# Two norms in a fused two-block transformer kernel: who writes the closing rows' high and low parts, and who sums the input's squares

## The chip, the cores and the metric

One core of one Trainium2 chip runs the whole program as one launch. The metric is the device time of that core in microseconds (us), the median of three runs. The program has PE (TensorE), ACT (ScalarE), DVE (VectorE), POOL (GpSimd) and SP (the queue that issues the weight loads) working beside each other, joined by semaphores.

## The reference, cut to what matters

Two transformer-like blocks follow each other, on 256 tokens of width 2048, in float32. The change touches two norms:

```
def first_block(x, ...):
    h = rms_norm(x, norm_mix_g)         # the input norm
    u = h @ w_in
    ...
    h = rms_norm(x, norm_ffn_g)
    x = x + square(relu(h @ ffn_w1)) @ ffn_w2
    return rms_norm(x, final_norm_g)    # the first block's closing norm
def second_block(x, ...):
    h = rms_norm_2(x, attn_norm_g)      # follows at once: a second norm of the same rows
    proj = h @ w_in_2 + b_in_2
```

`rms_norm(x, g)` is `x / sqrt(mean(x*x) + eps) * g` over the 2048 channels of a token.

## The kernel before, in words

**Layout.** `x` stands in SBUF as 16 tiles of 128 channels by 256 tokens (`KT` = 16, `T` = 256). Two neighbouring tiles are a pair (512 columns); `pair(x, v)` is pair v of 8. Every large product is one *phase*: for each *unit* v (two output tiles, 256 output channels) it runs over *chunks* of four channel tiles, four chunks to a unit in the phases of interest. A chunk of weights is 128x1024 float32 (512 KB).

**Precision.** A product is made of three matmuls in the type fp32r: high weight by high activation, high by low, low by high. So each chunk must be split: ACT writes `hi` (a copy that rounds, line 370), DVE writes `lo = raw - hi` (line 487), and PE then runs 24 matmuls (lines 664 to 666). Activations are split likewise into `a[:, kt, 0, :]` (high) and `a[:, kt, 1, :]` (low). The scale of a norm is not applied to the activations but to the products: the activations carry only the gain, and DVE multiplies by `rstd` when it empties a PSUM bank.

**Order.** A ring of four slots holds raw, hi and lo. SP loads chunk n when `lo` of chunk n-4 is written (line 316). ACT writes `hi` when the slot's raw has landed and PE has used the slot. Each engine takes its work in program order. In step v, ACT does the four `hi` of unit v and then the *finish* of unit v-1 (`act_finish`); DVE does the four `lo` of unit v and then the *evacuation* of unit v-1 (`evacuate`: here line 510, `x = acc + x`); POOL does what is left of the unit (`pool_finish`). Across a phase's border the last unit of the old phase is finished in step 0 of the new phase. PE has two PSUM banks for units, and chunk k of unit 0 of a phase that reads what the old phase writes waits for the pairs 2k and 2k+1.

**The input norm** (function `mixers`). The kind "emit" makes the split of `x * norm_mix_g` while `x` arrives in four DMAs: ACT writes the high pairs (`emit_high`, line 379), DVE the low ones (`emit_low`, line 391), and POOL sums the squares (`emit_sum`, lines 408 to 413): it squares pairs 0 to 3 itself and adds pairs 4 to 7, squared by ACT (line 383). PE adds the two remaining tiles over the channels by two matmuls against a matrix of ones (`sum_squares`, line 681), put between chunks 1 and 2 of unit 1 of the first phase `rwkv_in`. ACT takes the root (line 339), DVE the reciprocal (line 472), and the first bank can be emptied.

**The closing rows.** The last quarter of the first block's second feed-forward product (phase `ffn2`, eight units, kind "resid" with `gsq`) gives the rows `x`; the next phase `in_a` reads them split, with the gain `gg = final1_g * norm2_g`. Per unit: DVE adds (line 510); ACT writes `th = x*gg` (line 434), `tq2 = (x*final1_g)^2` (line 438), `tq = x^2` (line 439), and copies `th` into the high part (line 442); POOL adds `tq` into `sq` (line 611), `tq2` into `sq2` (line 613) and writes the low part `th - high` (line 618), on whose semaphore `s_pool` PE waits. After unit 0 of `in_a`, `sum_squares` adds `sq` and `sq2` by matmuls (lines 681, 684).

Of the kernel before, what the change touches and what calls it, by code (L numbers as in the profile page):

```python
# [25 lines left out]
P = 128  # L26
T = 256
# [90 lines left out]
class Phase:  # L118
# [22 lines left out]
    lead: bool = False  # L141
    gsq: str = ""
    double: object = None
    base: object = None
# [4 lines left out]
class Kind:  # L149
# [12 lines left out]
    "rwkv": Kind(1, 1), "z": Kind(0, 0, 1), "conv": Kind(3, 1, 1), "acc": Kind(),  # L162
    "resid": Kind(0, 0, 1, 1, 1), "emit": Kind(), "sumsq": Kind(0, 0, 1, 1),
    "relu2": Kind(0, 1, 1, 1), "gate": Kind(2, 1, 1), "val": Kind(0, 1, 1, 1),
# [23 lines left out]
class Stream:  # L188


    def __init__(self, nc, stack, dram):
# [5 lines left out]
        def sem(name):  # L197
            return stack.enter_context(nc.semaphore(name))
# [31 lines left out]
        self.s_ehigh = sem("emitted_high")  # L230
        self.s_elow = sem("emitted_low")
        self.s_esq = sem("emitted_squares")
        self.s_esum = sem("emitted_sum")
        self.s_elink = sem("pool_link_e")
        self.s_first = sem("first_norm_steps")
# [118 lines left out]
    def act_split(self, eng, ph, v, j, emit=None, squares=None):  # L354
        for k in range(ph.nc):
            if squares and k < 2:
                for pv in (4 + 2 * k, 5 + 2 * k):
                    self.emit_square(eng, squares, pv)
            if emit:
                for pv in (2 * k, 2 * k + 1):  # L360
                    self.emit_high(eng, emit, pv)
            self.act_chunk(eng, ph, v, j, k)
# [19 lines left out]
    def emit_square(self, eng, ph, pv):  # L382
        eng.activation(self.square_slot(pv), pair(self.x, pv), ACT.Square).then_inc(self.s_esq, 1)

    def square_slot(self, pv):
        return (self.th[:, 0], self.th[:, 1], self.ta[:], self.tq[:])[pv % 4]

    def emit_low(self, eng, ph, pv):
# [4 lines left out]
        ins.then_inc(self.s_elow, 1)  # L393

    def emit_sum(self, eng, ph, spare):
        e = ph.base["emits"]
        links = [e * 10]

        def link(ins):
            links[0] += 1  # L400
            ins.then_inc(self.s_elink, 1)
            eng.wait_ge(self.s_elink, links[0])
        at_least(eng, self.s_sum, ph.base["norm"])
        for pv in range(4):
            if ph.src:
                ph.src(eng, pv)
            xp = pair(self.x, pv)
            link(eng.tensor_tensor(spare[:] if pv else self.sq[:], xp, xp, ALU.mult))
            if pv:
                link(eng.tensor_tensor(self.sq[:], self.sq[:], spare[:], ALU.add))  # L410
        for pv in range(4, 8):
            eng.wait_ge(self.s_esq, e * 4 + pv - 3)
            ins = eng.tensor_tensor(self.sq[:], self.sq[:], self.square_slot(pv), ALU.add)
            if pv < 7:
                link(ins)
        ins.then_inc(self.s_esum, 1)
        eng.wait_ge(self.s_esum, e + 1)

    def act_finish(self, eng, ph, v, s):
# [7 lines left out]
        done = self.s_fin  # L427
        if kind in ("resid", "sumsq"):
            at_least(eng, self.s_pool, v + b["pool"])
            if kind == "sumsq":  # L430
                eng.activation(self.tq[:], pair(self.x, v), ACT.Square).then_inc(done, 1)
                return
            for t in range(2):
                ins = eng.activation(self.th[:, s, t, :], tile(self.x, v * 2 + t), ACT.Copy,
                                     scale=self.gain(ph.g, v * 2 + t))
            ins.then_inc(self.s_alink, 1)
            for t in range(2 if ph.gsq else 0):
                eng.activation(self.tq2[:, t, :], tile(self.x, v * 2 + t), ACT.Square, scale=self.par(ph.gsq, v * 2 + t))
            eng.activation(self.tq[:], pair(self.x, v), ACT.Square)
            eng.wait_ge(self.s_alink, v + (b["alink"] + 1))  # L440
# [49 lines left out]
    def evacuate(self, eng, ph, v, s):  # L490
# [14 lines left out]

        if kind in ("resid", "acc", "sumsq"):
            xp = pair(self.x, v)
            if isinstance(v, int) and v < 2 and ph.x_after:
                eng.wait_ge(self.s_fin, ph.x_after)
            eng.tensor_tensor(xp, got, xp, ALU.add).then_inc(self.s_free, 1)  # L510
            return
        if kind == "plain":
# [78 lines left out]


    def pool(self, eng, phs):
        for ph in phs:
            if ph.k.pool:
                def step(v, j, ph=ph):
                    self.pool_finish(eng, ph, v, (ph.base["u"] + j) % 2)
                self.loop(eng, ph, step)

    def pool_finish(self, eng, ph, v, s):  # L600
        b = ph.base
        eng.wait_ge(self.s_fin, v + (b["fin"] + 1))
        if ph.kind in ("resid", "sumsq"):
            if isinstance(v, int) and v == 0:
                at_least(eng, self.s_sum, b["norm"])
                ins = eng.tensor_copy(self.sq[:], self.tq[:])
                if ph.gsq:
                    eng.tensor_copy(self.sq2[:], self.tq2[:])
            else:
                at_least(eng, self.s_pool, v + b["pool"])  # L610
                ins = eng.tensor_tensor(self.sq[:], self.sq[:], self.tq[:], ALU.add)
                if ph.gsq:
                    eng.tensor_tensor(self.sq2[:], self.sq2[:], self.tq2[:], ALU.add)
            if ph.kind == "sumsq":
                ins.then_inc(self.s_pool, 1)
                return
# [15 lines left out]
    def unit(self, eng, ph, v, j, beside=None):  # L632
# [5 lines left out]
        for k in range(ph.nc):  # L638
# [5 lines left out]
            if isinstance(v, int) and v == 0 and ph.after:  # L644
                if self.emitted(ph):
                    eng.wait_ge(self.s_elow, ph.after.base["emits"] * KT // 2 + 2 * (k + 1))
                else:
                    eng.wait_ge(self.s_pool, ph.after.base["pool"] + 2 * (k + 1))
# [22 lines left out]
    def sum_squares(self, eng, ph):  # L671

        if self.emitted(ph):
            if ph.x_ready:
                ph.x_ready(eng)
            eng.wait_ge(self.s_esum, ph.after.base["emits"] + 1)
        else:
            eng.wait_ge(self.s_pool, ph.base["pool"])
        at_least(eng, self.s_root, ph.norm - 1)
# [1671 lines left out]
def feed_forwards(nc, dram, s, a1, out_dram, states):  # L2351
    with ExitStack() as st:
# [18 lines left out]
        for q in range(4):  # L2371
# [4 lines left out]
            else:  # L2376
                down = s.phase("ffn2", "ffn2", 8, 4, 2, a1, "resid", out=s.a0, w0=32 * q, after=up, g=s.gg[:],
                               gsq="final1_g")
# [140 lines left out]
def mixers(nc, dram, s, s_load, s_prm, s_const, s_zero):  # L2519

    with ExitStack() as st:
# [3 lines left out]
        with ExitStack() as rg:  # L2525
            s.ring(rg, "_in")
            spare = alloc(nc, rg, "spare_in", [P, 2, T])

            def loaded(eng, pv):
                if pv % 2 == 0:  # L2530
                    eng.wait_ge(s_load[pv // 2], 16)
            emit = s.phase("emit", "", KT // 2, 0, 2, None, "emit", out=s.a0, g="norm_mix_g", src=loaded)
            rw = s.phase("rwkv_in", "w_in", RWKV_TILES // 2, 4, 2, s.a0, "rwkv", out=u, after=emit,
# [5 lines left out]
            with nc.Block() as block:  # L2539
# [15 lines left out]
                @block.scalar  # L2555
                def _(eng):
                    eng.wait_ge(s_prm, 16)
                    s.act(eng, phs, emit=emit)

                @block.vector  # L2560
                def _(eng):
# [3 lines left out]
                    s.dve(eng, phs, emit=emit)  # L2565

                @block.gpsimd
                def _(eng):
                    s.emit_sum(eng, emit, spare)

# [128 lines left out]
```

## Time and profile before

| what | us |
|---|---|
| median of three runs | 3022.34 (3020.24 to 3022.94) |
| the profiled execution's own time | 3016.13 |
| its span in the trace | 3014.4 |
| PE busy | 2844.4 (94% of the span) |
| DVE busy | 1842.2 (61%) |
| ACT busy | 1240.3 (41%) |
| POOL busy | 534.3 (18%) |

The busy times are shares of the whole span; PE is the engine that is nearly always at work. The profile shows a start time from the span's start for every instruction, and for an idle time what ended it. A float32 matmul leaves two records of PE, an fp32r one leaves one.

### The profile page before, as it was taken

The numbers are of one execution on the slowest core, as the hardware profiler recorded it, in microseconds if no ns is written. First come the engines' busy times: TensorE is split into PE (matmuls) and PEld (weight loads), VectorE is DVE, ScalarE is ACT, GpSimd is POOL, SyncE is SP. The second block draws the span as 40 slices with busy tenths as digits, with TensorE's granted clock in tenths as the row PEclk, the third lists the DMA queues.
The fourth block names the chain that finished last, engine by engine and source line by source line (L and its number), as shares of the span: only waits on it lengthen the run. The fifth ranks groups of instructions, "written<-read, shape, count | busy, mean of one in ns | idle before, by whom it ended". The sixth has DMA issues, their size and how long they took to land. (4 is left out here: it accounts for less than half of the span.)

```text
span 3014.4 us, 60669 instructions
## 1 busy us (share of the span) xinstructions
PE 2844.4 (94%) x24170; PEld 2787.3 (92%) x24170; DVE 1842.2 (61%) x2092; ACT 1240.3 (41%) x1492; POOL 534.3 (18%) x592
## 2 busy tenths in 40 slices
PE   7999687789999899999999989999999999999997
PEld 7998586589998899999999989998999999999997
DVE  7657744656443565555555566799657655755665
ACT  4344211344333454343444453543454443443343
POOL 1000120248000324910173140000121000010011
PEclk9999788899999999999999999999999999999999
DMA  6553000355552556576566755554555665566564
GB/s 230 193 192 119 15 1 1 134 167 174 188 189 70 192 189 195 189 236 196 188 200 192 232 169 176 200 179 169 173 197 182 199 194 187 191 199 197 189 194 142
DMA packets 138262, 513.90 MB, mean 170 GB/s; under 512 B 15344, under 2 KB 15600, under 8 KB 136816
## 3 DMA queue, kind: packets, MB, share of 16 engines
q1 hardware_dynamic: 138096, 511.58, 51.6%
q8 instruction: 117, 1.92, 0.3%
q14 instruction: 49, 0.40, 0.0%
HBM read 503.12 MB, written 8.40 MB: 170 GB/s over the span
## 5 line engine op out<-in xcount | busy, mean ns | idle before, releaser
L664 PE MATMUL acc<-a,hi 128*128 128x256 f32 x5504 | 1528.1, 278 | 31.1 <-DVE lo L487 20.9
L665 PE MATMUL acc<-a,hi 128*128 128x256 f32 x5504 | 1521.9, 277 | 0.0
L666 PE MATMUL acc<-a,lo 128*128 128x256 f32 x5504 | 1521.9, 277 | 0.0
L487 DVE TENSOR_TENSOR lo<-raw,hi 128x1024 fp32r<-128x1024 f32 x704 | 920.7, 1326 | 685.9 <-ACT hi L370 684.1
L664 PEld LDWEIGHTS acc<-a,hi 128*128 128x128 f32 x5504 | 1035.8, 188 | 36.4 <-issue 29.2
L665 PEld LDWEIGHTS acc<-a,hi 128*128 128x128 f32 x5504 | 1035.9, 188 | 0.8 <-issue 0.5
L666 PEld LDWEIGHTS acc<-a,lo 128*128 128x128 f32 x5504 | 1035.7, 188 | 0.0
L370 ACT ACTIVATE hi<-raw 128x1024 fp32r<-128x1024 f32 x704 | 732.1, 1056 | 636.6 <-PE acc L666 616.8
L618 POOL TENSOR_TENSOR a<-th,a 128x512 f32 (+1 forms) x88 | 137.6, 1564 | 1381.9 <-ACT a L442 1381.8
L487 DVE TENSOR_TENSOR lo_x<-raw_x,hi_x 128x1024 fp32r<-128x1024 f32 x128 | 176.2, 1386 | 166.6 <-ACT hi_x L370 166.3
L664 PE MATMUL acc<-a,hi_x 128*128 128x256 f32 x768 | 215.7, 281 | 30.5 <-DVE lo_x L487 30.3
L664 PE MATMUL acc<-a,hi_in 128*128 128x256 f32 x768 | 213.5, 278 | 17.4 <-DVE lo_in L487 17.4
L370 ACT ACTIVATE hi_x<-raw_x 128x1024 fp32r<-128x1024 f32 x128 | 134.8, 1059 | 194.6 <-PE acc L666 120.5
L665 PE MATMUL acc<-a,hi_x 128*128 128x256 f32 x768 | 214.7, 280 | 0.0
L666 PE MATMUL acc<-a,lo_x 128*128 128x256 f32 x768 | 214.5, 279 | 0.0
L665 PE MATMUL acc<-a,hi_in 128*128 128x256 f32 x768 | 212.7, 277 | 0.0
L666 PE MATMUL acc<-a,lo_in 128*128 128x256 f32 x768 | 212.7, 277 | 0.0
L664 PEld LDWEIGHTS acc<-a,hi_x 128*128 128x128 f32 x768 | 147.0, 191 | 31.5 <-issue 23.6
L487 DVE TENSOR_TENSOR lo_in<-raw_in,hi_in 128x1024 fp32r<-128x1024 f32 x96 | 117.0, 1233 | 78.1 <-ACT hi_in L370 78.1
L664 PEld LDWEIGHTS acc<-a,hi_in 128*128 128x128 f32 x768 | 145.0, 189 | 18.0 <-DVE lo_in L487 18.0
L370 ACT ACTIVATE hi_in<-raw_in 128x1024 fp32r<-128x1024 f32 x96 | 100.6, 1058 | 117.4 <-PE acc L666 105.2
L665 PEld LDWEIGHTS acc<-a,hi_x 128*128 128x128 f32 x768 | 147.0, 191 | 0.1
(496 smaller groups left out, 2977.8 us busy)
## 6 DMA issues: line engine op xcount, KB each, us to landing
raw<-in_ffn SPq DMA_DIRECT2D x256, 512.0 KB, 4.1
raw_in<-in_w_in SPq DMA_DIRECT2D x96, 512.0 KB, 3.5
raw<-in_w_in SPq DMA_DIRECT2D x92, 512.0 KB, 3.3
raw<-in_up_gate SPq DMA_DIRECT2D x88, 512.0 KB, 3.7
raw<-in_up_val SPq DMA_DIRECT2D x88, 512.0 KB, 4.2
raw<-in_down SPq DMA_DIRECT2D x88, 512.0 KB, 4.1
raw_x<-in_w_out SPq DMA_DIRECT2D x32, 512.0 KB, 4.3
raw_x<-in_wq SPq DMA_DIRECT2D x32, 512.0 KB, 3.3
```

The source lines that it names most:

```text
L370: eng.activation(self.hi[:, slot, :], self.raw[:, slot, :], ACT.Copy).then_inc(self.s_hi, 1)
L487: eng.tensor_tensor(self.lo[:, slot, :], self.raw[:, slot, :], self.hi[:, slot, :].bitcast(F32), ALU.subtract).then_inc(self.s_lo, 1)
L618: eng.tensor_tensor(out[:, :, 1, :], self.th[:, s], out[:, :, 0, :].bitcast(F32), ALU.subtract).then_inc(self.s_pool, 1)
L664: eng.matmul(out, self.hi[:, slot, cols], a[:, 0, :], start=opens, stop=False)
L665: eng.matmul(out, self.hi[:, slot, cols], a[:, 1, :], start=False, stop=False)
L666: ins = eng.matmul(out, self.lo[:, slot, cols], a[:, 0, :], start=False, stop=closes)
```

## The change

In the closing rows ("gained", a new kind for the last ffn2 phase), ACT writes `x*gg` into the high part directly, so `th` and the copy are gone; it does so before it waits for POOL; then it writes the two squares. DVE writes the low part with two SCALAR_TENSOR_TENSOR per pair (`x*gg - high`), one unit late: right after the addition of unit v it writes the low part of unit v-1, and after the last unit both. POOL only adds the squares. PE's chunk k waits for `s_glow`, the DVE's semaphore.

In the input norm, ACT squares all eight pairs, in steps of three, three and two ahead of the first three chunks of unit 1, into the tiles 32 to 47 of `u`, which are free then. POOL does nothing. PE sums them by sixteen matmuls against the ones, at the same place between chunks 1 and 2 of unit 1. ACT also starts with a copy of one column, after DVE's clearing of the pads.

```diff
 def act_split(...):
     for k in range(ph.nc):
-            if squares and k < 2:
-                for pv in (4 + 2 * k, 5 + 2 * k):
-                    self.emit_square(eng, squares, pv)
+            for pv in range(3 * k, min(3 * k + 3, KT // 2)) if squares else ():
+                self.emit_square(eng, squares, pv)
...
 def emit_square(self, eng, ph, pv):
-        eng.activation(self.square_slot(pv), pair(self.x, pv), ACT.Square).then_inc(self.s_esq, 1)
+        eng.activation(pair(ph.squares, pv), pair(self.x, pv), ACT.Square).then_inc(self.s_esq, 1)
...
-    def emit_sum(self, eng, ph, spare):
...
-        for pv in range(4):
...
-            link(eng.tensor_tensor(spare[:] if pv else self.sq[:], xp, xp, ALU.mult))
-            if pv:
-                link(eng.tensor_tensor(self.sq[:], self.sq[:], spare[:], ALU.add))
-        for pv in range(4, 8):
-            eng.wait_ge(self.s_esq, e * 4 + pv - 3)
-            ins = eng.tensor_tensor(self.sq[:], self.sq[:], self.square_slot(pv), ALU.add)
...
 def act_finish(self, eng, ph, v, s):
+            if ph.gsq:
+                out = pair(ph.out, v, ph.t0)
+                for t in range(2):
+                    ins = eng.activation(out[:, t, 0, :], tile(self.x, v * 2 + t), ACT.Copy,
+                                         scale=self.gain(ph.g, v * 2 + t))
+                ins.then_inc(self.s_ghigh, 1)
+                at_least(eng, self.s_pool, v + b["pool"])
+                for t in range(2):
+                    eng.activation(self.tq2[:, t, :], tile(self.x, v * 2 + t), ACT.Square,
+                                   scale=self.par(ph.gsq, v * 2 + t))
+                eng.activation(self.tq[:], pair(self.x, v), ACT.Square).then_inc(done, 1)
+                return
...
 def evacuate(self, eng, ph, v, s):
             eng.tensor_tensor(xp, got, xp, ALU.add).then_inc(self.s_free, 1)
+            if ph.gsq:
+                if not (isinstance(v, int) and v == 0):
+                    self.gained_low(eng, ph, v - 1)
+                if isinstance(v, int) and v == ph.units - 1:
+                    self.gained_low(eng, ph, v)
...
+    def gained_low(self, eng, ph, v):
+        eng.wait_ge(self.s_ghigh, v + 1)
+        out = pair(ph.out, v, ph.t0)
+        for t in range(2):
+            ins = eng.scalar_tensor_tensor(out=out[:, t, 1, :], in0=tile(self.x, v * 2 + t),
+                                           scalar=self.gain(ph.g, v * 2 + t), in1=out[:, t, 0, :].bitcast(F32),
+                                           op0=ALU.mult, op1=ALU.subtract)
+        ins.then_inc(self.s_glow, 1)
...
 def pool_finish(self, eng, ph, v, s):
-            if ph.kind == "sumsq":
+            if ph.kind == "sumsq" or ph.gsq:
                 ins.then_inc(self.s_pool, 1)
                 return
...
 def unit(self, eng, ph, v, j, beside=None):
+                elif ph.after.gsq:
+                    eng.wait_ge(self.s_glow, 2 * (k + 1))
...
 def sum_squares(self, eng, ph):
-            eng.wait_ge(self.s_esum, ph.after.base["emits"] + 1)
...
+            eng.wait_ge(self.s_esq, (ph.after.base["emits"] + 1) * KT // 2)
+            at_least(eng, self.s_root, ph.norm - 1)
+            for kt in range(KT):
+                ins = eng.matmul(self.work[:, 3, 0:T], self.const("ones"), ph.after.squares[:, kt, :],
+                                 start=kt == 0, stop=kt == KT - 1)
+            ins.then_inc(self.s_sum, 1)
+            return
...
 def mixers(...):
+                           squares=u[:, 2 * KT:3 * KT, :])
...
                 @block.scalar
                 def _(eng):
+                    eng.wait_ge(s_zero, 1)
+                    eng.activation(s.eps[:, 2:3], s.eps[:, 0:1], ACT.Copy)
                     eng.wait_ge(s_prm, 16)
...
-                @block.gpsimd
-                def _(eng):
-                    s.emit_sum(eng, emit, spare)
```

## Rows read from the trace of the kernel before

**Rows 1.** Waits inside the whole span: us in total, times, longest.
```profile
PE acc L664 <- POOL a L618: 8.0, 4, 6.4
```
**Rows 2.** Timeline of PE, first block: start us, us, what, idle before.
```profile
15.04 0.58 PE L664 MATMUL acc<-a,hi_in 128*128 128x256 f32 x1 [15.04 <-DVE lo_in L487]
...
27.37 0.39 PE L664 MATMUL acc<-a,hi_in 128*128 128x256 f32 x1 [1.77 <-DVE lo_in L487]
```
**Rows 3.** Timeline of DVE, 0 to 70 us.
```profile
7.56 5.21 DVE L391 SCALAR_TENSOR_TENSOR a<-x,prm,a 128x256 fp32r<-128x256 f32 x4 [5.55 <-ACT a L379]
12.69 2.29 DVE L487 TENSOR_TENSOR lo_in<-raw_in,hi_in 128x1024 fp32r<-128x1024 f32 x1
14.90 1.66 DVE L391 SCALAR_TENSOR_TENSOR a<-x,prm,a 128x256 fp32r<-128x256 f32 x4
16.49 1.21 DVE L487 TENSOR_TENSOR lo_in<-raw_in,hi_in 128x1024 fp32r<-128x1024 f32 x1
```
**Rows 4.** Timeline of ACT, 0 to 70 us.
```profile
5.22 1.28 ACT L379 ACT_TABLE_LOAD   x1 [5.22 <-DMA x<-in_x]
6.52 1.70 ACT L379 ACTIVATE a<-x,prm 128x256 fp32r<-128x256 f32 x4
...
15.76 1.04 ACT L370 ACTIVATE hi_in<-raw_in 128x1024 fp32r<-128x1024 f32 x1
16.71 1.14 ACT L383 ACTIVATE th_in<-x 128x512 f32<-128x512 f32 x2
```
**Rows 5.** Timeline of SP's queue, 0 to 70 us: when loads are issued.
```profile
1.65 0.42 SPq L317 DMA_DIRECT2D raw_in<-in_w_in  x1
...
5.62 0.44 SPq L2548 DMA_DIRECT2D consts<-in_consts  x1
```
**Rows 6.** DMA issues in three stretches, from 1.65, 5.62 and 15.01 us: KB, us to landing.
```profile
raw_in<-in_w_in SPq DMA_DIRECT2D x1, 512.0 KB, 5.6
...
consts<-in_consts SPq DMA_DIRECT2D x1, 1280.0 KB, 12.7
...
raw_in<-in_w_in SPq DMA_DIRECT2D x1, 512.0 KB, 4.5
```
**Rows 7.** Timeline of PE: the first block's two sum matmuls and the next chunk.
```profile
35.65 1.02 PE L681 MATMUL work<-sq,consts 128*128 128x256 f32 x4
...
36.32 0.47 PE L664 MATMUL acc<-a,hi_in 128*128 128x256 f32 x1
```
**Rows 8.** Timeline of PE at 2002 us: a train of float32 matmuls, two records each.
```profile
2002.39 0.59 PE L2249 MATMUL acc<-s_xr,s_tab 128*128 128x256 f32 x2
2002.82 0.59 PE L2249 MATMUL acc<-ub,s_tab 128*128 128x256 f32 x2
```
**Rows 9.** Windows at the border: us; busy PE, PEld, DVE, ACT, POOL; PEclk, DMA, GB/s.
```profile
1792.56:1798.98 6.42, 0.00 (x0) 0.03 (x1) 5.00 (x3) 3.28 (x4) 5.82 (x4) 0.84 0.34 121
1798.98:1804.01 5.03, 5.03 (x25) 5.03 (x26) 0.94 (x1) 0.00 (x0) 1.06 (x2) 0.53 0.65 201
```
**Rows 10.** Waits of PE, 1755 to 1792 us.
```profile
PE acc L664 <- DVE lo L487: 0.9, 2, 0.6
PE acc L664 <- issue: 0.6, 1, 0.6
```
**Rows 11.** Timeline of DVE in the last closing unit, 1762 to 1840 us.
```profile
1782.54 7.08 DVE L487 TENSOR_TENSOR lo<-raw,hi 128x1024 fp32r<-128x1024 f32 x4 [4.05 <-ACT hi L370]
1789.54 0.68 DVE L510 TENSOR_TENSOR x<-acc,x 128x512 f32<-128x512 f32 x1
```
**Rows 12.** Timeline of ACT in the last closing unit.
```profile
1790.25 0.91 ACT L434 ACTIVATE th<-x,gains 128x256 f32<-128x256 f32 x2 [4.98 <-DVE x L510]
...
1792.39 0.61 ACT L442 ACTIVATE a<-th 128x512 fp32r<-128x512 f32 x1
```
**Rows 13.** Timeline of POOL in the last closing unit.
```profile
1793.16 1.27 POOL L611 TENSOR_TENSOR sq<-sq,tq 128x512 f32<-128x512 f32 x1 [5.76 <-ACT a L442]
1794.38 2.25 POOL L613 TENSOR_TENSOR sq<-sq,tq 128x512 f32<-128x512 f32 x1
1796.59 2.24 POOL L618 TENSOR_TENSOR a<-th,a 128x512 f32 x1
```

More of the change, by code:

```diff
@@ L142 @@
     gsq: str = ""
+    squares: object = None
     double: object = None
@@ L162 @@
     "rwkv": Kind(1, 1), "z": Kind(0, 0, 1), "conv": Kind(3, 1, 1), "acc": Kind(),
-    "resid": Kind(0, 0, 1, 1, 1), "emit": Kind(), "sumsq": Kind(0, 0, 1, 1),
+    "resid": Kind(0, 0, 1, 1, 1), "gained": Kind(0, 0, 1, 1), "emit": Kind(), "sumsq": Kind(0, 0, 1, 1),
     "relu2": Kind(0, 1, 1, 1), "gate": Kind(2, 1, 1), "val": Kind(0, 1, 1, 1),
@@ L231, in __init__ @@
         self.s_elow = sem("emitted_low")
+        self.s_ghigh = sem("gained_high")
+        self.s_glow = sem("gained_low")
         self.s_esq = sem("emitted_squares")
-        self.s_esum = sem("emitted_sum")
-        self.s_elink = sem("pool_link_e")
         self.s_first = sem("first_norm_steps")
@@ L393, in emit_low @@
         ins.then_inc(self.s_elow, 1)
-    def emit_sum(self, eng, ph, spare):
[L396 to L403, printed above, removed]
-        for pv in range(4):
-            if ph.src:
-                ph.src(eng, pv)
-            xp = pair(self.x, pv)
-            link(eng.tensor_tensor(spare[:] if pv else self.sq[:], xp, xp, ALU.mult))
-            if pv:
-                link(eng.tensor_tensor(self.sq[:], self.sq[:], spare[:], ALU.add))
-        for pv in range(4, 8):
-            eng.wait_ge(self.s_esq, e * 4 + pv - 3)
-            ins = eng.tensor_tensor(self.sq[:], self.sq[:], self.square_slot(pv), ALU.add)
[L414 to L417, printed above, removed]
     def act_finish(self, eng, ph, v, s):
@@ L427, in act_finish @@
         done = self.s_fin
-        if kind in ("resid", "sumsq"):
-            at_least(eng, self.s_pool, v + b["pool"])
+        if kind in ("resid", "gained", "sumsq"):
             if kind == "sumsq":
+                at_least(eng, self.s_pool, v + b["pool"])
                 eng.activation(self.tq[:], pair(self.x, v), ACT.Square).then_inc(done, 1)
                 return
+            if ph.gsq:
[4 more added lines that the diff above has]
+                ins.then_inc(self.s_ghigh, 1)
+                at_least(eng, self.s_pool, v + b["pool"])
+                for t in range(2):
[3 more added lines that the diff above has]
+                return
+            at_least(eng, self.s_pool, v + b["pool"])
             for t in range(2):
@@ L436, in act_finish @@
             ins.then_inc(self.s_alink, 1)
-            for t in range(2 if ph.gsq else 0):
-                eng.activation(self.tq2[:, t, :], tile(self.x, v * 2 + t), ACT.Square, scale=self.par(ph.gsq, v * 2 + t))
             eng.activation(self.tq[:], pair(self.x, v), ACT.Square)
@@ L504, in link @@
             eng.wait_ge(self.s_link, v * k.links + (b["links"] + steps[0]))
-        if kind in ("resid", "acc", "sumsq"):
+        if kind in ("resid", "gained", "acc", "sumsq"):
             xp = pair(self.x, v)
@@ L602, in pool_finish @@
         eng.wait_ge(self.s_fin, v + (b["fin"] + 1))
-        if ph.kind in ("resid", "sumsq"):
+        if ph.kind in ("resid", "gained", "sumsq"):
             if isinstance(v, int) and v == 0:
@@ L607, in pool_finish @@
                 if ph.gsq:
-                    eng.tensor_copy(self.sq2[:], self.tq2[:])
+                    ins = eng.tensor_copy(self.sq2[:], self.tq2[:])
             else:
@@ L612, in pool_finish @@
                 if ph.gsq:
-                    eng.tensor_tensor(self.sq2[:], self.sq2[:], self.tq2[:], ALU.add)
-            if ph.kind == "sumsq":
+                    ins = eng.tensor_tensor(self.sq2[:], self.sq2[:], self.tq2[:], ALU.add)
+            if ph.kind == "sumsq" or ph.gsq:
                 ins.then_inc(self.s_pool, 1)
@@ L675, in sum_squares @@
                 ph.x_ready(eng)
-            eng.wait_ge(self.s_esum, ph.after.base["emits"] + 1)
-        else:
-            eng.wait_ge(self.s_pool, ph.base["pool"])
+            eng.wait_ge(self.s_esq, (ph.after.base["emits"] + 1) * KT // 2)
[5 more added lines that the diff above has]
+            return
+        eng.wait_ge(self.s_pool, ph.base["pool"])
         at_least(eng, self.s_root, ph.norm - 1)
@@ L2376, in feed_forwards @@
             else:
-                down = s.phase("ffn2", "ffn2", 8, 4, 2, a1, "resid", out=s.a0, w0=32 * q, after=up, g=s.gg[:],
+                down = s.phase("ffn2", "ffn2", 8, 4, 2, a1, "gained", out=s.a0, w0=32 * q, after=up, g=s.gg[:],
                                gsq="final1_g")
@@ L2526, in mixers @@
             s.ring(rg, "_in")
-            spare = alloc(nc, rg, "spare_in", [P, 2, T])
             def loaded(eng, pv):
@@ L2531, in loaded @@
                     eng.wait_ge(s_load[pv // 2], 16)
-            emit = s.phase("emit", "", KT // 2, 0, 2, None, "emit", out=s.a0, g="norm_mix_g", src=loaded)
+            emit = s.phase("emit", "", KT // 2, 0, 2, None, "emit", out=s.a0, g="norm_mix_g", src=loaded,
+                           squares=u[:, 2 * KT:3 * KT, :])
             rw = s.phase("rwkv_in", "w_in", RWKV_TILES // 2, 4, 2, s.a0, "rwkv", out=u, after=emit,
```

2 lines of the change are left out of this document (removed).

## The prediction

> **What bounds the kernel now.** I read the page first: PE is busy 94% of the span, so time can be won only where PE stands still or where its clock is low. The waits of PE then name the places. Of four waits for POOL's low part, one takes 6.4 of 8.0 us [rows 1]: it is at the border between the closing rows and `in_a`. The first block's timeline shows the other large one: PE does nothing until 15.04, and later waits 1.77 us more for a `lo` [rows 2]. The windows at the border show what the stall brings behind it: 6.42 us idle, and then a chunk of 24 matmuls that takes 5.03 us at a granted clock of 0.53, the 1.2 GHz level [rows 9]. The other chunks run at the 2.4 GHz level: three of them fill 27.37 to 35.65, 8.28 us for 72 matmuls with one restart, so about 2.72 each [rows 2, 7]. The low clock thus costs 5.03 - 2.72 = 2.31 us more. Ahead of the border PE loses 1.5 us in three short stalls [rows 10].
>
> **The border, part by part.** The last unit's chain is: DVE adds at 1789.54; ACT starts `th` at 1790.25, ends `tq` as the copy begins, at 1792.4, and copies until 1793.00; POOL then works 1.27 + 2.25 + 2.24 us, one after the other, and ends at 1798.83, when PE goes on [rows 9, 11 to 13]. After the change PE's chunk 3 needs only the addition, ACT's two copies (0.91, the row of `th`) and DVE's pair. A pair of SCALAR_TENSOR_TENSOR takes half of 1.66 = 0.83 us where POOL is still, half of 5.21 = 2.6 where it works [rows 3]. POOL is still here, because its sums start behind `tq`; I take 0.83. DVE first does unit 6's pair, 1790.22 to 1791.05, then waits for the high part (1791.16) and ends unit 7's at 1792.0. PE went idle at 1792.56 [rows 9]. So even with the addition at its old time the wait of 6.42 us is gone, and with no idle time the 2.31 us of low clock. What is late next is `s_pool`, for which the sum matmuls behind chunk 3 wait: `tq` is ready at 1792.4 and POOL's two sums (1.27 + 2.25) end at 1796.0, while chunk 3 would end at 1792.56 + 2.72 = 1795.3: 0.7 us of waiting. But the addition itself comes earlier, by the next paragraph, and then I cost this wait at nothing.
>
> **The units before it.** In these units the engines turn in a serial ring: four `lo` (7.08), the addition (0.68), ACT's finish (1790.25 to 1793.00, 2.75), then `hi` (1.04) and again `lo`, 11.6 us with no gaps counted, against 4 x 2.72 = 10.9 of PE [rows 4, 11, 12]. That is where the 1.5 us of stalls are from [rows 10]. The change takes the copy's 0.6 us off ACT and 2.24 us of POOL. The four `lo` would take 4 x 1.21 alone [rows 3]; POOL's 5.8 us make 7.1 of them, and with 3.5 us, I estimate 6.0. The ring falls by 1.1 + 0.6 to about 9.9 to 10.1, under PE's 10.9, so the stalls go: -1.5. The DVE's added pairs (0.83 a unit, seven inside the phase) stand in the 4.05 us in which DVE waits for ACT's `hi` [rows 11]; without that cover they would cost 0.83 a unit. Behind the pair in DVE's queue is the next unit's `lo`, and PE waits for that; the wait added, `s_ghigh` of a unit whose high part was written a whole unit ago, is met except in the last unit. Border in sum: -6.42 - 2.31 - 1.5 = **-10.2 us**. Bounds: -7.7 if the 1.5 stay and the 0.7 to 1.0 of the sums is waited for; -10.6 if the restart costs of the stalls go too.
>
> The row here is that a DVE pair takes 0.83 or 2.6 us by whether POOL works [rows 3]. The Trainium skill (SBUF — State Buffer, "SBUF: two separate sides") says of this that DVE and GpSimd share a port pair by an exclusive lock, that a DVE operation with two SBUF inputs against a GpSimd one that reads SBUF takes it, and that the loser blocks for the whole instruction. It speaks against moving the low part to DVE, as both its inputs are in SBUF while POOL keeps its sums. By that rule alone each of the two instructions waits out one POOL instruction. It becomes the last rival below.
>
> **The first block.** *Start.* The `x` part lands at 5.22. ACT then loads its table (1.28) and makes its first high pairs from 6.52 [rows 4]. With the small copy, the load is done behind the clearing of the pads, before 5.22: four high tiles end at 6.92. Raw chunk 0 lands at 1.65 + 5.6 = 7.25 [rows 5, 6], `hi` until 8.3. DVE writes two low pairs in 1.66 instead of 5.21 because POOL is still, and `lo` of chunk 0 in 1.2 instead of 2.29 [rows 3]: 8.35 to 9.6. PE starts at 9.6, not 15.04.
>
> The next activation stands 1.30 us behind the start of the table load [rows 4]. The Trainium skill (ScalarE: Activation LUTs, "What ACT_TABLE_LOAD costs") puts another 1.38 us of draining beside it; by that the hidden load would be worth 2.66, and the start no earlier, as raw chunk 0 binds.
>
> *Chunks.* PE's time from 15.04 to 35.65 for six chunks is 20.6 us, 1.9 of it idle with half a us of restarts [rows 2, 7]: 18.2 of work, the low clock at its start included, which I leave as it is. `hi` of chunk 3 is not later than before (15.76 to 16.8), so its `lo` is ready by 18.2, and PE wants it at 9.6 + 4.4 + 5.4 = 19.4 [rows 4]. Chunk 4's load is issued earlier (9.6 instead of 15.01), but lies behind the constants, which land at 5.62 + 12.7 = 18.3; it landed at 19.5 and will do so again [rows 5, 6]; `hi` and `lo` bring it to PE at 21.9, when PE wants it at 22.1. ACT's squares (0.57 each, [rows 4]) are eight instead of four: three before `hi` 4, at 16.8 to 18.5, hidden by the wait for that load; three before `hi` 5, which makes its `lo` 24.6 against 24.8 wanted; two before `hi` 6. All is just in time. Chunk 5 ends at 9.6 + 18.2 = 27.8, 7.8 us earlier than before.
>
> *Sum.* PE then runs 16 float32 matmuls for 2. In a train one takes 0.43 us [rows 8]; two took 35.65 to 36.32, 0.67 [rows 7]. So 0.67 + 14 x 0.43 = 6.7 us. If they went at 0.34 (half of 0.67) it would be 5.4. Chunk 6 starts at 27.8 + 6.7 = 34.5, against 36.32: **-1.8 us**. The root, the reciprocal and the first bank's evacuation hang on the sum's end as before. POOL's ten operations (some 14 us) leave nothing on the path. Bounds: -3.2 (cheap matmuls) to +1 (load 4 a us late, and low clock a little longer).
>
> **Sum.** -10.2 - 1.8 = -12.0 on the profiled execution: 3016.1 to 3004.1. It lies 6.2 below the median of the runs shown, so I put the difference on the median: 3022.3 - 12.0 = **3010.3**.
>
> **The rivals.**
> *A, the first block gives nothing.* The earlier start is worth 7.8 us before the sum; the sum takes 6.1 back. Three arrivals are within 0.2 us of their time. If raw chunk 4 or the squares come 1 to 2 us late, or PE's clock stays low for a second chunk (2.3), it is a draw: 3022.3 - 10.2 + 0.5 = 3012.6. For it: the close times; against: ACT was never held by a load before chunk 6. Chance 0.22.
> *B, POOL's sums take over at the border.* The 1.5 us stay because DVE stays behind, and PE waits 0.7 to 1.0 for `s_pool`: 3022.3 - 7.7 - 1.8 = 3012.8. For it: the row where POOL's second sum takes 2.25 for 1.27 [rows 13]. Against: the ring's 10.1 under 10.9. Chance 0.13.
> *C, DVE becomes the bound of the closing units: slower.* Beside POOL's work the pair costs 2.6 [rows 3] and, if ACT's finish or POOL's sums drift onto it, no longer hides in the 4.05: the ring is 10.1 + 2.6 = 12.7, 1.8 over PE, in eight units +14.6, against the 12.0 and the 1.5 of old stalls counted in it: 3022.3 + 14.6 - 12.0 = 3024.9. It decides from a ring of 12.4 us. Against: POOL has nothing to do between the addition and `tq`. The page on the port named above would have it go this way. Chance 0.04.
> *D, the low part is not what PE waited for last* (another semaphore was met only just before): most of the 6.42 stays, 3022.3 - 1.5 - 1.8 - 2 = 3017. The row names POOL's line 618 and its end is 0.15 before the start, so 0.04.
>
> **How the numbers follow.** Forecast 0.57, A 0.22, B 0.13, C 0.04, D 0.04. About 0.2% (6 us) is what a measurement of this kernel can tell from no change. The range must hold the forecast's bounds and A and B: from -13.8 with 2 us of the runs' own spread, 3006.5, to A and B together (3022.3 - 7.7 + 0.5 = 3015.1) with a us on top, 3016.0. Faster by over 0.2%: forecast, A and nearly all of B, 0.91; same: D and the rest of B and C, 0.06; slower: 0.03.
>
> **What would show it.** Right: the first matmul at 9.6; no long PE wait before chunk 4; 16 matmuls from about 27.8 to 34.5; at the border no PE wait over 0.5 us and a granted clock of 1.00; DVE pairs of 0.83 us standing before an idle time. Wrong: a PE wait for `s_glow` or `s_pool` at the border, pairs of 2.6 us, chunk 4 waiting for its load, or chunks of 5 us behind the first one.

## The result, and the profile after

The median of six runs of the kernel after is 3006.16 us (3002.10 to 3012.48), that of six runs of the kernel before, taken beside them, 3020.22 (3017.42 to 3022.94). The ratio is 0.9953, with a 95% interval of 0.9943 to 0.9963: 14.2 us less on 3020, between 11.2 and 17.2. The change made the kernel faster, as forecast; the forecast was 12.0 less, and the median lies 0.3 under the range, which began at 3006.5. The profiled execution after took 3006.09 (before: 3016.13), only 10.0 less; the experiments below say why this pair shows too little.

**The border between the closing rows and `in_a`.** One window over the stretch from ACT's first work on the closing rows to the root behind the border tells the whole result there. The columns are those of [rows 9]. The kernel before, from ACT's start on unit 0 (1708.86) to the root (1805.93):

```profile
1708.86:1805.93 97.07, 89.13 (x752) 88.20 (x751) 59.47 (x39) 53.16 (x80) 44.91 (x26) 0.96 0.54 174
```

The same stretch of the kernel after:

```profile
1711.28:1797.03 85.75, 85.75 (x752) 85.54 (x751) 57.80 (x55) 50.17 (x72) 27.14 (x18) 1.00 0.58 190
```

PE does the same 752 records and is now busy for the whole stretch, at a granted clock of 1.00. It is 11.32 us shorter: 7.94 of idle time gone (97.07 - 89.13; the 6.42 of [rows 9] and the 1.5 of [rows 10]) and 3.38 of busy time (89.13 - 85.75), which is the slow chunk (2.31) and a rest of 1.07, which I put down to the restarts behind the four stalls (e4_wait_pool below prices one at 0.3). DVE has 16 instructions more and POOL 8 fewer.

The timeline after, DVE in a middle closing unit and then behind the last one:

```profile
1747.30 4.93 DVE L471 TENSOR_TENSOR lo<-raw,hi 128x1024 fp32r<-128x1024 f32 x3 [2.69 <-ACT hi L370]
1752.88 1.23 DVE L471 TENSOR_TENSOR lo<-raw,hi 128x1024 fp32r<-128x1024 f32 x1 [0.65 <-ACT hi L370]
1754.02 0.68 DVE L494 TENSOR_TENSOR x<-acc,x 128x512 f32 x1
1754.62 0.87 DVE L586 SCALAR_TENSOR_TENSOR a<-x,gains,a  x2
...
1764.90 0.68 DVE L494 TENSOR_TENSOR x<-acc,x 128x512 f32 x1
...
1785.58 1.23 DVE L471 TENSOR_TENSOR lo<-raw,hi 128x1024 fp32r<-128x1024 f32 x1 [0.72 <-ACT hi L370]
1786.72 0.68 DVE L494 TENSOR_TENSOR x<-acc,x 128x512 f32<-128x512 f32 x1
1787.32 0.87 DVE L586 SCALAR_TENSOR_TENSOR a<-x,gains,a 128x256 fp32r<-128x256 f32 x2
1788.38 0.88 DVE L586 SCALAR_TENSOR_TENSOR a<-x,gains,a 128x256 fp32r<-128x256 f32 x2 [0.19 <-ACT a L409]
```

POOL in the same place:

```profile
1789.83 1.30 POOL L610 TENSOR_TENSOR sq<-sq,tq 128x512 f32<-128x512 f32 x1 [7.20 <-ACT tq L416]
1791.09 2.28 POOL L612 TENSOR_TENSOR sq<-sq,tq 128x512 f32<-128x512 f32 x1
```

and PE's sum matmuls:

```profile
1795.11 1.02 PE L687 MATMUL work<-sq,consts 128*128 128x256 f32 x4
1795.97 1.03 PE L690 MATMUL work<-sq,consts 128*128 128x256 f32 x4
```

The pairs cost 0.87 and the last low part is ready at 1789.26. PE's sums begin at 1795.11, so chunk 3 began 2.7 before, at about 1792.4, 3.1 us after its low part. POOL's sums end at 1793.37, 1.7 ahead of PE's, and are not waited for. The additions stand 10.88 apart (1754.02 to 1764.90), four chunks of PE. DVE again waits for ACT's `hi` before the last of the four `lo` (0.65 and 0.72 idle), where they filled DVE without a gap in [rows 11].

**The first block.** ACT in the timeline after:

```profile
0.74 1.28 ACT L2563 ACT_TABLE_LOAD   x1 [0.74 <-PEq L2694]
2.05 0.20 ACT L2563 ACTIVATE eps<-eps 128x1 f32<-128x1 f32 x1
5.31 1.71 ACT L379 ACTIVATE a<-x,prm 128x256 fp32r<-128x256 f32 x4 [3.06 <-DMA x<-in_x]
7.40 1.06 ACT L370 ACTIVATE hi_in<-raw_in 128x1024 fp32r<-128x1024 f32 x1 [0.39 <-DMA raw_in<-in_w_in]
...
35.46 0.48 ACT L340 ACTIVATE root<-work,eps 128x256 f32<-128x256 f32 x1 [7.81 <-PE work L680]
```

DVE:

```profile
6.37 1.67 DVE L388 SCALAR_TENSOR_TENSOR a<-x,prm,a 128x256 fp32r<-128x256 f32 x4 [4.35 <-ACT a L379]
8.49 1.23 DVE L471 TENSOR_TENSOR lo_in<-raw_in,hi_in 128x1024 fp32r<-128x1024 f32 x1 [0.46 <-ACT hi_in L370]
```

PE, its first matmul and its waits in the first 60 us (total, times, longest):

```profile
9.78 0.58 PE L665 MATMUL acc<-a,hi_in 128*128 128x256 f32 x1 [9.78 <-DVE lo_in L471]
```
```profile
PE acc L665 <- DVE lo_in L471: 10.1, 2, 9.8
```

and its sum matmuls, one line of the kernel (the last two numbers: first and last start), with the chunk behind them in the timeline:

```profile
L680 PE MATMUL work<-u,consts x32: 377/379/379, 28.4 to 35.0; 128*128 128x256 f32 x32
```
```profile
35.08 0.47 PE L665 MATMUL acc<-a,hi_in 128*128 128x256 f32 x1
```

PE starts at 9.78 instead of 15.04 and stands still once more only, for 0.4, and that behind the sum, ahead of unit 2, as it did before. The first four low tiles take 1.67 instead of 5.21, the first `lo` 1.23 instead of 2.29 [rows 3]. Six chunks end at 28.36 instead of 35.65, 7.3 us earlier. Then the sixteen matmuls run until 35.08, where chunk 6 begins (36.32 in [rows 7]), and the root starts at 35.46 instead of 36.71: 1.25 are left.

### The profile page after: what moved, and what is told of

It is laid out like the page before. It is cut to its first block and busy times, and to the rows that moved or that the text cites. A ratio compares the mean times of both kernels' runs of the same rounds, so it can differ in the third digit from the quotient of the medians.

```text
span 3004.3 us, 60723 instructions
## 1 busy us (share of the span) xinstructions
PE 2846.4 (95%) x24198; PEld 2790.8 (93%) x24198; DVE 1836.8 (61%) x2108; ACT 1240.2 (41%) x1489; POOL 501.2 (17%) x573
## 5 line engine op out<-in xcount | busy, mean ns | idle before, releaser
L617 POOL TENSOR_TENSOR a<-th,a 128x512 f32 (+1 forms) x80 | 119.5, 1494 | 1377.8 <-ACT a L426 1377.7
L665 PE MATMUL acc<-a,hi_in 128*128 128x256 f32 x768 | 213.4, 278 | 10.1 <-DVE lo_in L471 10.1
L667 PEld LDWEIGHTS acc<-a,lo_x 128*128 128x128 f32 x768 | 147.3, 192 | 0.0
```

The lines of the kernel that those rows point to most:

```text
L617: eng.tensor_tensor(out[:, :, 1, :], self.th[:, s], out[:, :, 0, :].bitcast(F32), ALU.subtract).then_inc(self.s_pool, 1)
L665: eng.matmul(out, self.hi[:, slot, cols], a[:, 0, :], start=opens, stop=False)
L667: ins = eng.matmul(out, self.lo[:, slot, cols], a[:, 0, :], start=False, stop=closes)
```

## The experiments

Small terms are read from each experiment's trace, at the places where the changed code ends; the times are used for effects of several us. The starts and lengths in us of all thirteen profiles, from ACT's rows: the root of the first block; then from it to the first residual unit of the first output product (nothing in it is changed); to the first closing unit (unchanged); the border's stretch as above; to the last root (unchanged).

| kernel | first root | to output product | to closing rows | border | to last root |
|---|---|---|---|---|---|
| before | 36.71 | 554.29 | 1117.86 | 97.07 | 1196.27 |
| e7_before | 36.62 | 558.63 | 1120.63 | 97.63 | 1195.38 |
| e1_first | 34.83 | 557.80 | 1120.57 | 97.85 | 1196.25 |
| e2_closing | 38.22 | 557.70 | 1118.39 | 85.75 | 1194.80 |
| after | 35.46 | 557.80 | 1118.02 | 85.75 | 1195.13 |
| e5_after | 36.01 | 557.89 | 1117.41 | 85.75 | 1194.60 |
| e4_wait_pool | 34.84 | 556.98 | 1117.91 | 86.99 | 1195.39 |
| e8_third | 36.07 | 557.37 | 1118.70 | 85.75 | 1194.79 |
| e9_late_pairs | 35.34 | 553.90 | 1120.05 | 85.75 | 1196.89 |
| e10_late_third | 35.17 | 557.09 | 1121.04 | 88.10 | 1196.22 |
| e11_late_table | 36.37 | 557.55 | 1117.99 | 85.75 | 1194.55 |
| e3_sum_r | 30.30 | 555.62 | 1120.34 | 85.75 | 1194.63 |
| e6_sum_r | 30.69 | 555.56 | 1118.97 | 85.76 | 1195.41 |

### The input norm alone

```diff
 # the kernel after, with the last ffn2 phase as before
-                down = s.phase("ffn2", ..., a1, "gained", out=s.a0, ...)
+                down = s.phase("ffn2", ..., a1, "resid", out=s.a0, ...)
...
```

> Only the input norm is changed; the closing rows are as before. Theory 1 (the profile after is read rightly: the sum's sixteen matmuls give back most of the early start): the root's start moves from 36.71 to about 35.5, the border's wait of 6.4 us for POOL's low part stays, and the time falls by 1.3 us, which can't be told from no change. Rival (the border's gain is only about 9 us and the rest of the 14 us between the medians comes from the input norm): the time falls by 4 us or more.

Measured: 3018.95 (3016.19 to 3021.87, 11 runs) against 3019.53 before; ratio 0.9998 (0.9989 to 1.0007), so no difference that can be told. The root starts at 34.83, 0.7 ahead of the 35.5 expected. The border is the old one, with a stretch of 97.85 and PE's wait (1790 to 1815 us):

```profile
PE acc L667 <- POOL a L619: 6.4, 1, 6.4
```

The rival's 4 us are outside the interval (+2.1 to -3.3), so theory 1 is left.

### The closing rows alone

```diff
 # the kernel after, with the first block's input norm as before
+    def emit_sum(self, eng, ph, spare):
...
-                    eng.wait_ge(s_zero, 1)
-                    eng.activation(s.eps[:, 2:3], s.eps[:, 0:1], ACT.Copy)
```

> Only the closing rows are changed; the input norm is as before. Theory 1: the border's stall (6.42), the slow chunk (2.3) and the stalls of the units (1.5, with their restarts some 2.5) go, so from the first closing unit to the root behind the border the trace is 11.3 us shorter, and the time falls by 11 to 12 us. Rival (a part of the 14 us is from the input norm): it falls by less than 10.

Measured: 3006.42 (3004.71 to 3008.81, 5 runs), ratio 0.9956 (0.9942 to 0.9969): 13.3 us less, a little over the 11 to 12 expected, with an interval of 9.4 to 17.5. The times alone hardly exclude the rival's "less than 10"; the border's stretch, 85.75 as expected, does it with the table: 11.3 us or more are won there. That is nearly the whole gain. The profile shows something else in the first block, which is the old one here; two starts of PE behind stalls, then the windows of PE's chunks, with the columns of [rows 9]:

```profile
22.40 0.38 PE L695 MATMUL acc<-a,hi_in 128*128 128x256 f32 x1 [1.06 <-DVE lo_in L501]
...
27.20 0.38 PE L695 MATMUL acc<-a,hi_in 128*128 128x256 f32 x1 [1.77 <-DVE lo_in L501]
```

```profile
22.40:27.20 4.80, 3.04 (x24) 2.84 (x24) 4.80 (x6) 1.15 (x2) 2.46 (x2) 1.00 0.33 109
27.20:37.16 9.96, 9.96 (x73) 9.96 (x74) 4.58 (x4) 2.34 (x2) 0.00 (x0) 0.83 0.80 253
```

Chunks 3 to 5 take 9.96 us here, in the profile of before 8.28 [rows 2, 7]. The granted clock is 0.83: behind a stall of 1.06 and one of 1.77 us, PE ran some sixteen matmuls at the 1.2 GHz level. So the root behind the old first block starts at 36.71 and 36.62 in two profiles and at 38.22 in this one.

### The sum in the faster type

```diff
+        if pv == KT // 2 - 1:
+            ph.x_ready(eng)
+            eng.activation(ph.ones, self.const("ones"), ACT.Copy).then_inc(self.s_esq, 1)
...
-                ins = eng.matmul(self.work[:, 3, 0:T], self.const("ones"), ph.after.squares[:, kt, :],
+                ins = eng.matmul(self.work[:, 3, 0:T], ph.after.ones, ph.after.squares[:, kt, :],
...
+            sqr = alloc(nc, rg, "squares_r", [P, KT, T], F32R)
+            onr = alloc(nc, rg, "ones_r", [P, P], F32R)
```

> The kernel after, with the squares and the ones written in the type fp32r, so that the sixteen sum matmuls leave one record each, as the product's do. Theory 1 (PE's sum is what eats the early start): sixteen matmuls take 16 x 0.113 = 1.8 us plus 0.2, not 6.7; the root starts near 30.8 instead of 35.46, and the time falls by some 4.5 us against the kernel after (about 18 against before). Rival (something else, such as the loads of chunks 8 and on or DVE's chain behind the root, is late next): the root comes 4.6 us earlier but PE waits for a load or a lo within the next two units, and 2 us or less are left.

Measured: 3002.21 (2999.41 to 3004.95, 5 runs), ratio to before 0.9944 (0.9931 to 0.9958). PE's sixteen matmuls in the timeline, one record each now:

```profile
28.19 2.07 PE L684 MATMUL work<-squares_r,ones_r 128*128 128x256 f32 x16
```

They start about where they did in the kernel after (28.36), but the root starts at 30.30, and the time is 17.3 us under before, where about 18 was expected. The rival's new wait is not there: PE stands still once behind it, for 0.4 us, before unit 2, as it did in both kernels.

> The kernel with the fp32r sum again, beside the kernel after: theory 1 expects 4.5 us less than the kernel after, root at 30.3; rival: 2 us or less.

The same kernel again, beside the kernel after on one chip: 3001.50 (3000.61 to 3003.36, 5 runs) against 3006.31 (3005.23 to 3008.63), 4.8 less, and no run of one lies within those of the other. This version beats both kernels. It rounds the squares to fp32r, the type of the `hi` copies, which neither of them does.

### The kernels after and before once more

> The kernel after, unchanged, for a second profile and for a comparison on one chip with the kernel with the fp32r sum. Theory 1: the root of the first block starts at 34.8 to 35.5, the stretch from the first closing unit to the root behind the border is 85.7 us again, and the time is 13 to 14.5 us under the kernel before. What is left of the difference between two profiles lies in the stretch from 40 to 600 us, which the change doesn't touch, and takes either sign. Rival (the change makes that stretch slower): it is again 3 us longer than in the kernel before.

Measured: 3006.31 against 3019.68 before (9 runs), ratio 0.9955 (0.9942 to 0.9969). The border's stretch is 85.75 to the hundredth. The root of the first block is at 36.01, just outside the 34.8 to 35.5 expected.

> The kernel before, unchanged, for a second profile. Theory 1 (its gaps between the first chunks let PE's clock fall in some executions, so that one profile of it can't price the first block): the root starts anywhere from 36.7 to 38.3, and where it is late, chunks 3 to 5 take 10.0 us instead of 8.3 with matmuls 0.21 us apart. Rival (the first block's time is the same in each execution): 36.7 within 0.2. At the border both expect a wait of 6.4 us and a chunk of 5.0.

Measured: one time of 3022.82. Its root starts at 36.62, like the first profile's, so this run doesn't show the late case; e2_closing does. The border's slow chunk shows the scatter of the low clock (columns of [rows 9]):

```profile
1805.99:1811.25 5.26, 5.26 (x24) 5.26 (x25) 0.94 (x1) 0.00 (x0) 1.06 (x2) 0.50 0.58 192
```

It takes 5.26 at 0.50, where [rows 9] have 5.03 at 0.53, and the first sum matmuls behind it were slow too: the border's stretch is 97.63.

The table's unchanged columns settle the rest. The stretch from the first root to the output product took 554.29 us in the profile of before, which is 4.3 less than in the second profile of the same kernel; the kernel after has 557.80 and 557.89. e9_late_pairs, a kernel with the changed code, has 553.90. So this stretch takes either value whatever the change, and the rival (the change lengthens it) falls. It is why the first pair of profiles shows 10 us and the medians 14. What makes this stretch scatter stays open.

### A wait for POOL's sums put back

```diff
                     eng.wait_ge(self.s_glow, 2 * (k + 1))
+                    if k == 3:
+                        eng.wait_ge(self.s_pool, ph.after.base["pool"] + 8)
```

> The kernel after, with PE's chunk 3 behind the border waiting for POOL's sums too (they end at 1793.4, and PE wants the chunk about 1.0 us sooner). Theory 1 (a short stall costs itself alone; the low clock came with a stall of 6.4): chunk 3 starts about 1.0 us late and takes 2.7 us, granted clock 1.00, so +1.0 us at the root. Rival (any stall at this place brings the low clock): chunk 3 takes 5 us, +3.3 us.

Measured: one time of 3006.04; the chunk waits (timeline of PE, then the window behind it):

```profile
1791.94 0.36 PE L667 MATMUL acc<-a,hi 128*128 128x256 f32 x1 [0.94 <-POOL sq L612]
```
```profile
1792.00:1796.70 4.70, 4.70 (x34) 4.49 (x35) 2.58 (x3) 1.21 (x2) 1.00 (x2) 1.00 0.80 261
```

The stretch is 86.99, 1.24 longer: 0.94 of wait and 0.3 of restart, with the granted clock at 1.00. Here a stall of 0.94 did not bring the low clock, so the rival falls; behind the stall of 6.4 the clock was low in all three profiles that have it. The 0.3 is what theory 1 and the prediction's sum left at nothing: a restart costs that much beyond the idle time.

### A third POOL operation in each closing unit

```diff
             if ph.kind == "sumsq" or ph.gsq:
                 ins.then_inc(self.s_pool, 1)
+                if ph.gsq:
+                    eng.tensor_tensor(self.th[:, s], pair(self.x, v), pair(self.x, v), ALU.mult)
                 return
```

> The kernel after, with a third POOL operation in each closing unit (a product of 128x512 that nobody reads), behind the signal for its sums. Theory 1 (POOL's work beside DVE's is what made the old ring of a closing unit longer than PE's 10.9 us): the four lo of a unit take 7.1 us instead of 6.2, and the additions to x stand about 11.2 us apart instead of 10.88; PE's slack of some 3 us takes that up, so no time is lost. Rival (ACT's fourth operation was what made it longer): the additions stay 10.88 apart.

Measured: one time of 3006.60. The timeline of DVE:

```profile
1737.41 6.92 DVE L471 TENSOR_TENSOR lo<-raw,hi 128x1024 fp32r<-128x1024 f32 x4 [2.67 <-ACT hi L370]
1744.25 0.68 DVE L494 TENSOR_TENSOR x<-acc,x 128x512 f32 x1
...
1755.25 0.68 DVE L494 TENSOR_TENSOR x<-acc,x 128x512 f32 x1
```

The four `lo` take 6.92 without a gap (7.1 expected; 4.93 + 1.23 = 6.16 in the kernel after), and the additions stand 11.00 apart (1744.25 to 1755.25; 11.2 expected, 10.88 in the kernel after). No time is lost: 85.75. So POOL's third operation makes the `lo` 0.76 us longer and moves the ring over PE's 10.9 by itself. In the kernel before, with ACT's copy too, the additions stand 11.76 apart, from this one over six units to the 1789.54 of [rows 11]:

```profile
1718.97 0.68 DVE L510 TENSOR_TENSOR x<-acc,x 128x512 f32 x1
```

So POOL's operation is one term, the rival alone is wrong, and the 0.76 us that are left are in the main ACT's: DVE stands between the addition and the next `lo` for 4.05 [rows 11], here for 2.67 and the pair's 0.87.

### The pairs moved beside POOL's sums

```diff
                     self.split_low(eng, ph, v, j, k)
+                    if ph.kind == "gained" and k == 0 and not (isinstance(v, int) and v < 2):
+                        self.gained_low(eng, ph, v - 2)
...
-                if not (isinstance(v, int) and v == 0):
-                    self.gained_low(eng, ph, v - 1)
                 if isinstance(v, int) and v == ph.units - 1:
+                    self.gained_low(eng, ph, v - 1)
                     self.gained_low(eng, ph, v)
```

> The kernel after, with DVE's low pairs of the closing rows moved: pair v is written behind the first lo of unit v+2, where POOL's sums of another unit run, not behind the addition. The pairs 6 and 7 stay. Theory 1 (POOL's work beside it makes a DVE operation with two tensors from SBUF wait, and the pairs were cheap because they stood where POOL was still): a pair takes 1.7 to 2.6 us instead of 0.87; DVE then has lo 6.2, addition 0.7, pair 2.2 in a unit, the additions stand at up to 11.5 us from each other, and PE's slack takes most of it up: 0 to 0.5 us lost. Rival (the pair is cheap wherever it stands): 0.9 us a pair, additions 10.88 apart.

Measured: one time of 3005.94. The timeline of DVE in one unit, up to the next addition, and POOL's second sum:

```profile
1745.32 1.56 DVE L473 TENSOR_TENSOR lo<-raw,hi 128x1024 fp32r<-128x1024 f32 x1 [3.48 <-ACT hi L370]
1746.80 1.91 DVE L587 SCALAR_TENSOR_TENSOR a<-x,gains,a  x2
1748.63 3.48 DVE L473 TENSOR_TENSOR lo<-raw,hi 128x1024 fp32r<-128x1024 f32 x3
1752.03 0.68 DVE L496 TENSOR_TENSOR x<-acc,x 128x512 f32 x1
...
1762.91 0.68 DVE L496 TENSOR_TENSOR x<-acc,x 128x512 f32 x1
```
```profile
1745.75 2.28 POOL L613 TENSOR_TENSOR sq<-sq,tq 128x512 f32<-128x512 f32 x1
```

A pair takes 1.91 instead of 0.87, as theory 1 had it, but nothing is lost (85.75), and the additions stand 10.88 apart (1752.03 to 1762.91). The other part of the theory was wrong: I had added the dearer pair to `lo` at their old length. The `lo` behind it are cheaper. One unit's `lo` and pair are 1.56 + 1.91 + 3.48 = 6.95 us here, and 4.93 + 1.23 + 0.87 = 7.03 in the kernel after. What POOL's two sums cost DVE is about the same, whichever of its operations meets them.

> Both at once: the pairs moved beside POOL's sums, and POOL's third operation. This is the slower rival of the prediction made real. Theory 1: ring of a unit 6.9 + 0.7 + 2.6 + finish and hi 3.4 = 13.3 us against PE's 10.88, so over the six units that it lasts PE stalls for some 10 us less its slack of 3: +5 to +9 us from the first closing unit to the root behind the border (85.75 before). Rival (the slack and the order hide it): under 1 us.

Both edits at once, one time of 3011.55. DVE in one unit, with an addition ahead of it and one behind, then PE's waits from 1700 to 1815 us (total, times, longest):

```profile
1746.75 0.68 DVE L496 TENSOR_TENSOR x<-acc,x 128x512 f32 x1
1750.91 1.57 DVE L473 TENSOR_TENSOR lo<-raw,hi 128x1024 fp32r<-128x1024 f32 x1 [3.48 <-ACT hi L370]
1752.40 2.69 DVE L587 SCALAR_TENSOR_TENSOR a<-x,gains,a  x2
1755.02 3.48 DVE L473 TENSOR_TENSOR lo<-raw,hi 128x1024 fp32r<-128x1024 f32 x3
1758.43 0.68 DVE L496 TENSOR_TENSOR x<-acc,x 128x512 f32 x1
...
1770.06 0.68 DVE L496 TENSOR_TENSOR x<-acc,x 128x512 f32 x1
```
```profile
PE acc L668 <- DVE lo L473: 0.9, 2, 0.5
PE work L690 <- POOL sq L613: 0.5, 1, 0.5
```

The pair costs 2.69, about the 2.6 of rival C, the ring is 11.65 (1746.75 to 1770.06, two units: 23.31), and the stretch is 88.10: +2.35, less than half of the 5 to 9 expected. The mechanism is real and the price was too high by the same mistake: the 13.3 had counted POOL's time against both the pair and the `lo`.

### The table loaded late

```diff
-                    eng.wait_ge(s_zero, 1)
-                    eng.activation(s.eps[:, 2:3], s.eps[:, 0:1], ACT.Copy)
```

> The kernel after without the small copy that ACT makes first, so the table is loaded only when x has landed. Theory 1 (the load stood on the path to the first chunk): PE starts at 10.4 instead of 9.1 to 9.8, the sum and the root 0.7 to 1.0 later (root at 36.0 to 36.8). Rival (raw chunk 0's landing and the later parts of x bind, the load hides): PE starts as before, root at 34.8 to 36.1.

Measured: one time of 3006.22. ACT, then PE:

```profile
5.17 1.28 ACT L379 ACT_TABLE_LOAD   x1 [5.17 <-DMA x<-in_x]
6.46 1.71 ACT L379 ACTIVATE a<-x,prm 128x256 fp32r<-128x256 f32 x4
...
36.37 0.47 ACT L340 ACTIVATE root<-work,eps 128x256 f32<-128x256 f32 x1 [9.21 <-PE work L680]
```
```profile
10.43 0.58 PE L665 MATMUL acc<-a,hi_in 128*128 128x256 f32 x1 [10.43 <-DVE lo_in L471]
```

PE starts at 10.43, as theory 1 had it; in seven profiles with the small copy it starts at 9.08 to 10.00, and the root is at 34.83 to 36.07, mean 35.39. Here the root is at 36.37. Theory 1's 0.7 to 1.0 fits, but one profile against a scatter of 1.2 us can't settle a size.

## Why the forecast missed its range, and what of the prediction held

**The range.** The median came out 0.3 us under it. The step that failed is the last one of the sum, where I laid the difference on the median of three runs, 3022.3, as the time of the kernel before. The six runs taken beside the kernel after had 3020.22, and later ones 3019.53 (15 runs) and 3019.68 (9): the three runs stood 2.1 to 2.8 us high. I had seen their spread of 2.7 and that the profiled execution lay 6.2 below, and still let only 2 us for it. On 3020.2 the same sum gives 3008.2, and the same bounds a range from 3004.4, which holds the 3006.16. The second part is the size, -14.2 measured for -12.0 forecast; the term known to be too small in it is the restarts at the border. Neither part alone would have left the range. Nor does the 0.3 mean much by itself: six runs of the kernel after went from 3002.1 to 3012.5.

**The border** (forecast -10.2, measured -11.3 against the first profile of before, and -11.8 against the mean 97.5 of three): the idle time, the slow chunk and the three small stalls went as worked out. The term that was mis-sized is the restarts, which the sum has at nothing and the bounds at 0.4 ("-10.6 if the restart costs of the stalls go too"): they are 1.07 us in four stalls in the windows above, 0.3 for one in e4_wait_pool. The 6.42 and 2.31 were read from one execution, and two others have 97.63 and 97.85. `s_pool` cost nothing, as argued: POOL's sums end 1.7 us before PE wants them.

**The units before.** The ring fell under PE's 10.9: the additions stand 10.88 apart and no PE wait is left. While PE sets the pace, the ring's own length can't be read; e8_third less its third operation, 11.00 - 0.76, gives an estimate of 10.2 for the 9.9 to 10.1 forecast. The four `lo` take 6.16 for 6.0. The pairs took 0.87 for 0.83, in DVE's idle time.

By the Trainium skill (SBUF — State Buffer, "SBUF: two separate sides"), of a DVE operation with two SBUF inputs and a GpSimd one that reads SBUF, the one that starts second is blocked until the other's instruction has ended. The trace of e9_late_pairs agrees: the pair starts at 1746.80, while POOL's second sum runs until 1748.03, and ends at 1748.71, 0.7 behind it. What the prediction made of the rule was too much: POOL has one instruction there and not one for each of the two of a pair (1.91, that is 1.04 more; 2.69 with a third POOL operation behind it; where POOL worked on without a gap, two pairs took 5.21 [rows 3]), and what blocks the pair no longer blocks a `lo` (6.95 against 7.03).

**The first block** (forecast -1.8, measured -1.25 in the first pair of profiles): start 9.78 for 9.6, sum from 28.36 for 27.8, chunk 6 at 35.08 for 34.5, that is 6.72 for sixteen matmuls where 6.7 was forecast. No load held PE ahead of the sum. The seven profiles with the new code and the small copy have their root at 35.39 on average, the three with the old code at 37.18, which is -1.8; but without the one of the three that ran at the low clock it is 36.67 and -1.3, so that the mean hits the forecast is in part chance. The size is between the two. What I had not seen is that the old code sometimes lets the clock fall again between its chunks; it costs 1.6 us where it does. The times alone can't confirm this block (ratio 0.9998, 0.9989 to 1.0007).

**The rivals.** A (the first block a draw) is inside the interval of the times, but the latest root of the new code in those seven profiles, 36.07, is ahead of the earliest of the old, 36.62. B and D did not come. C did not come either, and e10_late_third, which makes its ring real in six of the eight units, costs 2.35, not 14.6. C's price added one cost twice (a ring of 12.7, where 11.65 came), and it took each us of the ring over PE's 10.9 as lost: 0.77 in six units would be 4.6, so PE's slack took up about half. Rival A was right about what eats the early start: with the sum in the other type, 4.8 us more were won.

In sum: -1.3 to -1.8 and -11.3 to -11.8 make -12.6 to -13.6, against 13.4 to 14.2 in the medians and ratios. What is left over is smaller than the intervals, and no run says where it is.

## What to carry to other kernels

Where an engine stalls at a phase's border, split the chain behind the last unit: write first what the next phase's first work needs, and let sums and statistics follow: here the sums are wanted one chunk, 2.7 us, later than the low part. Count a stall at its idle time, plus its restart, plus what the clock does behind it: here 6.4 us of idle time were worth nearly 9 (6.42 + 2.31, and 0.2 of a restart). And before work is moved to the engine that bounds the kernel, look at its type: sixteen float32 matmuls took back 6 of the 7.3 us that moving them had won. Last, lay a forecast on more than three runs of the kernel before: here their median stood 2 to 3 us from those of 6 to 15 runs, and that put the result outside a range that would else have held it.

## What was not expected of the hardware

- Sixteen sum matmuls of 128x128 by 128x256 take 6.7 us in float32 (two records each) and about 1.9 us in fp32r (one record each; the next chunk starts at 30.10 after 28.19).
- POOL's sum of 128x512 takes 1.30 us when it begins while DVE stands still, and the next one, which begins during a DVE operation, 2.28. DVE loses 1.3 to 1.4 us to the two, once, whichever operation it is in: 1.91 for a pair of 0.87, and then less on the `lo` behind it.
- Behind stalls of 1.06 and 1.77 us with one chunk between them PE's clock was low again in one profile (e2_closing, 0.83 over 9.96 us). Behind stalls of 0.15 and 1.77 in another it was not, nor behind a single one of 0.94. So the same code can take 1.6 us more or less in that place.
- Profiles of one kernel differ by up to 4.3 us in a stretch of 555 us that has no change; a pair of profiles is too little to price a change of 14 us.
